# Merging the branches and routing to the experts in one stage, tile by tile

### What is the reference?

```python
# end of the mixing sub-layer
y_conv, y_rwkv = conv_branch @ p_conv, (groupnorm(y) * gn_g + gn_b + bonus) * g @ p_rwkv
y = (g_conv * y_conv + g_rwkv * y_rwkv) @ w_o                    # 512 x 1024
x = x + gt1 * rmsnorm(y, norm_mix_post)
h = rmsnorm(x, norm_ffn_pre) * (1.0 + sc2) + sh2                 # "h2" in the kernel
# routing: 64 experts in 8 groups, 4 groups and 8 experts a token
scores = sigmoid(h @ w_router)
biased = scores + b_router
grp_score = top_k(biased.reshape(n, 8, 8), 2)[0].sum(-1)
_, top_grp = top_k(grp_score, 4)
masked = where(group is in top_grp, biased, -inf)
_, idx = top_k(masked, 8)
gate = scores[idx] / sum(scores[idx]) * 2.5
# each expert: (silu(t @ we_gate) * (t @ we_up)) @ we_down for its tokens, times gate
shared = (silu(h @ ws_gate) * (h @ ws_up)) @ ws_down
x = x + gt2 * rmsnorm(routed + shared, norm_ffn_post)
```

### What does the change do?

`merge` and `route` become one function, `merge_route`, in one block. h2 stays in SBUF for the transposes (it is still stored in DRAM, for the experts' gathers). On TensorE the transposes and logits of a tile stand between output projections of later tiles, and the last two tiles' beside the first products of the shared expert. The squares of the projection are taken half by half, and the product with `gt` no longer waits for the norm. Selection (`select`) and the token tables (`tabulate`) are done tile by tile, in buffers that earlier stages have left. The loads of the first experts' weights are spread: slot 0 once the branches are projected, slots 1 and 2 after the stores of h2, slot 3 when the tables are made, the down matrices after the shared expert. The ring's slots stand on other buffers, in the order (2, 1, 0, 3). The diff, cut to its core:

```diff
-def merge(nc, w, keep, mix):
+def merge_route(nc, w, keep, mix, moe):
...
+        h2 = moe.xg
+        scratch = mix.zr[:, 6:14, :].rearrange("p a s -> p (a s)")
...
         @block.sync
...
+            sp.dma_start(wr, w["w_router"][0].rearrange("(k p) n -> p k n", p=P)).then_inc(s_wr, 16)
+            sp.dma_start(br[:, :], w["b_router"][0].rearrange("(a n) -> a n", a=1).to_broadcast([P, NE])).then_inc(s_wr, 16)
+            sp.wait_ge(s_y, RT_)
+            for j, name in enumerate(("ws_gate", "ws_up")):
+                sp.dma_start(ws[:, j, :, :], w[name][0].rearrange("(k p) n -> p k n", p=P)).then_inc(s_ws, 16)
+            sp.wait_ge(s_p, KD)
+            sp.dma_start(wsd, w["ws_down"][0].rearrange("(k p) n -> p k n", p=P)).then_inc(s_ws, 16)
+            sp.wait_ge(s_p, 2 * KD)
+            sp.wait_ge(s_pV, 2 * KD)
+            moe.load_gate_up(sp, 0, 0)
             for t in range(NT):
-                sp.wait_ge(s_x1, t + 1)
+                sp.wait_ge(s_x1, 2 * t + 2)
                 sp.dma_start(keep.x1_dram[t * P:(t + 1) * P, :], x[:, t, :]).then_inc(s_st, 16)
-            for t in range(NT):
                 sp.wait_ge(s_h2, t + 1)
-                sp.dma_start(keep.h2_dram[t * P:(t + 1) * P, :], h2(t)).then_inc(s_st, 16)
+                sp.dma_start(keep.h2_dram[t * P:(t + 1) * P, :], h2[:, t, :]).then_inc(s_st, 16)
+            moe.load_gate_up(sp, 1, 1)
+            moe.load_gate_up(sp, 2, 2)
+            sp.wait_ge(s_done, 1)
+            sp.wait_ge(s_wr, 32)
+            moe.load_gate_up(sp, 3, 3)
+            sp.wait_ge(s_dn, NT)
+            for b in range(moe.RING - 1):
+                moe.load_down(sp, b, b)
             sp.wait_ge(s_st, 16 * 2 * NT)
...
         @block.scalar
...
+            for t in range(NT):
+                out_squares(t)
+                if t == NT - 1:
+                    take_turned(t - 1)
+                x1_squares(t)
+                if t == NT - 1:
+                    score(t - 1)
+                elif t:
+                    take_turned(t - 1)
+                    score(t - 1)
+            take_turned(NT - 1)
+            sigmoid(0)
+            score(NT - 1)
...
         @block.tensor
...
+            for t in range(2):
+                for half in range(2):
+                    out_half(t, half)
+            for t in range(2, NT):
+                out_half(t, 0)
+                turn(t - 2)
+                logits(t - 2)
+                out_half(t, 1)
+            turn(NT - 2)
+            logits(NT - 2)
+            shared_up(0)
+            turn(NT - 1)
+            logits(NT - 1)
+            shared_up(1)
+            places()
+            shared_down(0)
+            shared_up(2)
+            shared_down(1)
+            shared_up(3)
+            table()
+            shared_down(2)
+            shared_down(3)
...
         @block.vector
...
+            def out_gated(t):
+                for half in range(2):
+                    dve.wait_ge(s_osq, 2 * t + half + 1)
+                    V.tensor_tensor(h2[:, t, cols(half)], bank[(2 * t + half) % 4][:, :], gt[:, cols(half)], ALU.mult).then_inc(s_og, 1)
+            def x1_made(t):
                 dve.wait_ge(s_r, 2 * t + 1)
                 for half in range(2):
+                    dve.wait_ge(s_og, 2 * t + half + 1)
+                    V.scalar_tensor_tensor(out=x[:, t, cols(half)], in0=h2[:, t, cols(half)], scalar=rstd[:, 0, t:t + 1],
+                                           in1=x[:, t, cols(half)], op0=ALU.mult, op1=ALU.add).then_inc(s_x1, 1)
+            def h2_made(t):
+                dve.wait_ge(s_x1, 2 * t + 2)
+                V.tensor_tensor(h2[:, t, :], x[:, t, :], g2row, ALU.mult).then_inc(s_xg, 1)
+                dve.wait_ge(s_xg, t + 1)
+                dve.wait_ge(s_r, 2 * t + 2)
+                V.scalar_tensor_tensor(out=h2[:, t, :], in0=h2[:, t, :], scalar=rstd[:, 1, t:t + 1], in1=shift,
+                                       op0=ALU.mult, op1=ALU.add).then_inc(s_h2, 1)
...
+            for t in range(2):
+                out_gated(t)
+                x1_made(t)
+                h2_made(t)
+            for t in range(2, NT):
+                take_turned(t - 2)
+                if t == 2:
+                    select(0)
+                out_gated(t)
+                if t == 3:
+                    take_turned(2)
+                x1_made(t)
+                h2_made(t)
+                if t == 2:
+                    tabulate(0)
+            select(1)
+            take_turned(3)
+            select(2)
+            select(3)
             hidden(0)
+            tabulate(3)
             hidden(1)
+            tabulate(1)
+            tabulate(2)
...
             hidden(2)
...
+            hidden(3)
...
-def route(nc, w, keep, moe):
...
+    order = (2, 1, 0, 3)
+    moe.gate_up, moe.low = [moe.gate_up[i] for i in order], [moe.low[i] for i in order]
```

More of the change, by code:

```diff
@@ L1331, in rwkv, with old @@
     m.reset_semaphores()
-def merge(nc, w, keep, mix):
+MAXB = NE + S * TOPK // P - 1
+NO_TOKEN, NO_ROW = 8 * S, 16 * S * TOPK
+BIG = 1e30
+def merge_route(nc, w, keep, mix, moe):
     with ExitStack() as stack:
         m = Memory(nc, stack)
[L1339 to L1346, removed]
+        p_conv, p_rwkv, w_o, x = mix.p_conv, mix.p_rwkv, mix.w_o, mix.x
+        sq, h2T = mix.tail[:, 0:RT_, :], mix.tail
+        headones, br, sums, mean_sq, rstd = mix.headones, mix.br, mix.sums, mix.mean_sq, mix.rstd
+        co, y, gates, vec = mix.co, mix.zr[:, 0:4, :], mix.gates, keep.vec
+        stat = gates[:, NZ_GATE - 3, :]
+        h2 = moe.xg
+        ws = mix.late[:, :, :, :].rearrange("p j r s -> p j (r s)").rearrange("p j (k n) -> p j k n", k=KD)
+        wsd = co[:, :, :].rearrange("p r s -> p (r s)").rearrange("p (k n) -> p k n", k=2)
+        scratch = mix.zr[:, 6:14, :].rearrange("p a s -> p (a s)")
+        spare = [0]
+        def old(*shape):
+            size = 1
+            for n in shape:
+                size *= n
+            spare[0] += size
+            assert spare[0] <= 8 * S
+            flat = scratch[:, spare[0] - size:spare[0]]
+            names = "abc"[:len(shape)]
+            if len(shape) == 1:
+                return flat
+            return flat.rearrange("p (%s) -> p %s" % (" ".join(names), " ".join(names)), **dict(zip(names, shape)))
+        wr = old(KD, NE)
+        g8 = old(NT, NG, 8)
+        scores, biased, sel, gated, left, rank = (old(NT, NE) for _ in range(6))
+        values = old(NT, NE, 3)
+        gs, top4, top8 = (old(NT, 8) for _ in range(3))
+        gleft, gmask = old(NT, NG), old(NT, NG)
+        total, over, tokf, pf, bf = old(NT), old(NT), old(3, NT), old(1), old(4)
+        before = old(P)
+        cnt, more, ends, done_, part = (old(NE) for _ in range(5))
+        toki, pi = old(NT).bitcast(I32), old(1).bitcast(I32)
+        iota_i = mix.tail[:, RT_, :].bitcast(I32)
+        early = mix.p_conv[:, :, :].rearrange("p r n -> p (r n)")
+        sig, gu = (early[:, o:o + 2 * DE].rearrange("p (a n) -> p a n", a=2) for o in (0, 2 * DE))
+        hT = early[:, 4 * DE:6 * DE].rearrange("p (a k s) -> p a k s", a=2, k=2)
@@ L1399, in _ @@
             pool.wait_ge(s_g, 3)
+            pool.iota(toki, [[P, NT]], base=0, channel_multiplier=1).then_inc(s_io, 1)
+            pool.iota(pi, [[0, 1]], base=0, channel_multiplier=1).then_inc(s_io, 1)
+            pool.iota(iota_i, [[1, S]], base=0, channel_multiplier=0).then_inc(s_io, 1)
+            pool.memset(before, 1.0).then_inc(s_io, 1)
+            pool.wait_ge(s_io, 4)
+            pool.affine_select(out=before, in_=before, compare_op=ALU.is_gt, fill=0.0, base=0, pattern=[[1, P]],
+                               channel_multiplier=-1).then_inc(s_tri, 1)
+            pool.wait_ge(s_p, 2 * KD)
+            pool.memset(moe.offsets[:, 0:1], float(NO_TOKEN)).then_inc(s_io, 1)
+            pool.memset(moe.offsets[:, 1:2], float(NO_ROW)).then_inc(s_io, 1)
             for j in range(2 * NT):
                 kind, t = j % 2, j // 2
-                pool.wait_ge(s_oA, j + 1)
+                pool.wait_ge(s_mean, j + 1)
                 pool.tensor_tensor(rstd[:, kind, t:t + 1], mean_sq[:, kind, t:t + 1], keep.power[:, 0:1],
@@ L1418, in _, with mean @@
                 act.activation(sq[:, r, :], sq[:, r, :], ACT.Exp, scale=-0.5).then_inc(s_root, 1)
-            for t in range(NT):
-                act.wait_ge(s_o, 2 * t + 2)
+            def mean(kind, t):
+                link(act.activation(mean_sq[:, kind, t:t + 1], sums[:, kind, t, 0:1], ACT.Identity, bias=sums[:, kind, t, 1:2]))
+                act.activation(mean_sq[:, kind, t:t + 1], mean_sq[:, kind, t:t + 1], ACT.Copy, scale=1.0 / D,
+                               bias=RMS_EPS).then_inc(s_mean, 1)
@@ L1421, in _, with out_squares @@
+            def out_squares(t):
                 for half in range(2):
-                    act.wait_ge(s_y, RT_)
+                    act.wait_ge(s_o, 2 * t + half + 1)
+                    if t == 0 and half == 0:
```

(190 more changed lines are left out.)

299 lines of the change are left out of this document (24 added, 275 removed).

### What does the profiler show before the change?

One profiled execution on the slowest core, in us unless ns is written; L12 is line 12 of the kernel. 1 busy time (PEld: TensorE's weight loads), 2 busy tenths in 40 slices (PEclk: granted clock), 3 DMA queues, 4 the chain that ended last, 5 costly groups with the idle time before them and its releaser, 6 DMA issues. The chain is left out here.

```text
span 1505.4 us, 18800 instructions
## 1 busy us (share of the span) xinstructions
PE 1347.4 (90%) x5795; PEld 925.1 (61%) x5795; DVE 1044.6 (69%) x1646; ACT 613.5 (41%) x928; POOL 347.5 (23%) x350
## 2 busy tenths in 40 slices
PE   5899999955499799869699999999999999999947
PEld 3577676714489544344577776776777777776713
DVE  4449999969823352325688888888887888888617
ACT  3322222152123211311465565565565665665502
POOL 0334333233000000000223233233232233232200
PEclk9899999976799899989799999999999999999969
DMA  8343633210000430193499999999999999998358
GB/s 318 132 152 128 215 121 114 82 70 1 1 1 1 190 146 14 42 358 153 149 335 355 352 354 355 351 350 351 369 390 366 340 353 353 346 358 302 137 215 350
DMA packets 85842, 341.35 MB, mean 227 GB/s; under 512 B 16983, under 2 KB 20241, under 8 KB 58661
## 3 DMA queue, kind: packets, MB, share of 16 engines
q1 hardware_dynamic: 65976, 307.07, 54.3%
q0 software_dynamic: 19584, 33.60, 6.1%
q10 hardware_dynamic: 236, 0.09, 0.0%
HBM read 334.40 MB, written 44.04 MB: 251 GB/s over the span
## 5 line engine op out<-in xcount | busy, mean ns | idle before, releaser
L2153 DVE TENSOR_TENSOR gate_up_low<-gate_up,gate_up_high 128x1024 fp32r<-128x1024 f32 x204 | 245.1, 1222 | 47.3 <-ACT gate_up_high L2044 47.3
L2125 PE MATMUL py<-down_ring,hT 128*128 128x512 f32 x544 | 250.0, 602 | 0.9 <-ACT hT L2063 0.9
L2086 PE MATMUL p_gate_up<-gate_up_high,x_hi 128*128 128x512 f32 x544 | 242.7, 446 | 5.3 <-DVE x_lo L2162 5.3
L2086 PE MATMUL p_gate_up<-gate_up_low,x_hi 128*128 128x512 f32 x544 | 216.6, 398 | 0.0
L2086 PE MATMUL p_gate_up<-gate_up_high,x_lo 128*128 128x512 f32 x544 | 216.6, 398 | 0.0
L2044 ACT ACTIVATE gate_up_high<-gate_up 128x1024 fp32r<-128x1024 f32 x204 | 204.1, 1052 | 1.0 <-issue 0.8
L2125 PEld LDWEIGHTS py<-down_ring,hT 128*128 128x128 f32 x544 | 97.9, 190 | 98.8 <-issue 98.7
L2015 POOL TENSOR_TENSOR carrier<-offsets 1x1 f32<-1x1 f32 x136 | 30.7, 225 | 533.4 <-DVE tokens L2171 486.7
L269 POOL TENSOR_TENSOR ring_lo<-ring,w_hi 128x2048 fp32r<-128x2048 f32 x19 | 91.8, 4830 | 175.4 <-ACT w_hi L310 175.4
L2086 PEld LDWEIGHTS p_gate_up<-gate_up_high,x_hi 128*128 128x128 f32 x544 | 104.0, 191 | 45.4 <-issue 21.1
L429 PE MATMUL pz<-h_hi,w_hi 128*128 128x512 f32 x304 | 123.0, 405 | 7.3 <-DVE h_lo L497 4.7
(11 more groups left out here) (363 smaller groups left out, 2030.6 us busy)
## 6 DMA issues: line engine op xcount, KB each, us to landing
down_ring<-in_we_down SPq DMA_DIRECT2D x68, 1024.0 KB, 9.7
gate_up<-in_we_gate SPq DMA_DIRECT2D x51, 1024.0 KB
gate_up<-in_we_up SPq DMA_DIRECT2D x51, 1024.0 KB
ring<-in_w_ada SPq DMA_DIRECT2D x12, 2048.0 KB, 8.2
ring<-in_w_in SPq DMA_DIRECT2D x9, 2048.0 KB, 9.2
x_again<-in_we_gate SPq DMA_DIRECT2D x17, 1024.0 KB
x_again<-in_we_up SPq DMA_DIRECT2D x17, 1024.0 KB
rows<-expert_rows SPq DMA_DIRECT2D x6, 2048.0 KB, 18.4
```

What stands on the lines that cost most here:

```text
L2086: mm = pe.matmul(pgu[u % 2][:, :], x[:, u % 2, k, :], weights, start=(k == 0 and n == 0), stop=(k == KD - 1 and n == 2))
L2125: mm = pe.matmul(py[half][:, :], hT[:, u % 2, k, :], weights[:, k, half * N:half * N + N], start=(k == 0), stop=(k == 1))
L2153: V.tensor_tensor(moe.low[u % RING][:, :, piece(i), :], moe.gate_up[u % RING][:, :, piece(i), :], exact(w_hi[:, u % 2, :, piece(i), :]), A ...
```

### What were the times without the change?

| | us |
|---|---|
| median of 3 runs | 1511.27 |
| the three runs | 1507.0, 1511.27, 2799.18 |
| profiled execution | 1507.15 |
| its span | 1505.4 |
| TensorE busy | 1347.4 (90%) |
| VectorE busy | 1044.6 (69%) |
| ScalarE busy | 613.5 (41%) |
| mean granted TensorE clock | 0.942 of full |

### Did it help?

The kernel needs nearly the same time, 0.49% less.

The changed kernel takes 1501.67 us (median of 11 runs, 1499.07 to 1506.5) against 1509.91 us for the kernel before (median of 11 runs). One of those 11 runs took 2799.18 us, far more than the others, and the ratio leaves it out. The ratio is 0.9951, with a 95% interval of 0.9933 to 0.9969: a gain of 0.5%, some 7.4 us, where 14 to 17 were forecast. The time lies inside the predicted range, the gain is about half of the forecast one. The profiled execution took 1503.62 us, its span is 1501.9 us, and the mean granted clock is 0.94.

What follows compares the result with a forecast made beforehand. TensorE was taken to set the end: 138 us became 118 of work plus 5 to 6 waiting, experts 15 us sooner, less 1 for the gather. Net 14 off 1507, 3 added for the median, stated as 1494 us, between 1486 and 1502.

Steps and rivals of the forecast that it cites:

- 14 to 17: Whole kernel: net gain of 14 us on the profiled 1507 us, with 3 more for the median's place above it.
- what fills the gap: TensorE's 16.9 us before the first transpose: three tiles transposed between later work, one 7 us shared product covering most normalisation.
- 2 were called possible: Transposes of h2: running on a warmer TensorE, they may give 2 us back.
- 5 to 6 us of waiting left in the stage: TensorE, output projection to end of routing and shared expert: 5 to 6 us of waiting beside 118 us of work.
- each tile's wait for the copy of the transposed tile: TensorE between a tile's transposes and its logits: about 0.9 us for each tile.
- The four down products: Shared expert's down products on TensorE: about 0.5 us of waiting for each.
- 1 us lost for the first gather: Start of the experts: late weight loads, 5.2 MB or 13 us, meet the first gather of rows and cost 1 us.
- The forecast's worst case: Late loads come ahead of the first gathers, TensorE waits 13 us cold, first expert blocks run at low clock: 1515 us.
- the blocks of the experts: Experts' blocks: each bound by TensorE as before, with the first down product coming well after the late loads.
- 15 us sooner to the first product of the experts: End of routing and shared expert: the experts should begin 15 us sooner.
- 118 us: TensorE's work from output projection to routing's last small product: 118 of 138 us, so about 20 idle.
- 3 for the median above it: Whole kernel: 3 us added because the median stands above the profiled 1507 us.

### Why the prediction came out at twice the gain

**Main cause of the measured gain: the gap between the two stages is gone.** TensorE waited 16.94 us between the output projection and the first transpose of h2, for the last tile's normalisation, the end of one stage, and h2's way to memory and back. In the changed kernel the waits of TensorE from the start of the output projection to the end of the shared expert sum to 9.6 us instead of 21.4. Its busy time is 117 us in both, as 2.9 us won by faster transposes and 3.4 lost to a low clock nearly cancel. With the stages merged and h2 kept on the chip, but all transposes, logits and selections left behind the projection, the kernel took 0.9938 of the time before, against 0.9951 for the whole change, and where the 16.94 us had been it waited 4.60 and 0.95. So the merging carries the gain, and the interleaving tile by tile added none as it was ordered. What the removed barrier, h2's removed way through memory and the squares taken by halves gave apart was not measured.

**Right: what fills the gap.** The forecast that one shared product would cover most of the last tile's normalisation held: the last tile's transposes begin at 661.26 us straight behind that product, without a wait. The transposes took four times 1.04 instead of 7.09 us, 2.9 back where 2 were called possible: in the kernel before they began at a granted clock of 0.50, in the changed one it was 1.00 in all four groups.

**Wrong: 5 to 6 us of waiting left in the stage; it was 9.6.** The forecast priced each tile's wait for the copy of the transposed tile at 0.9 us, from the kernel before. That is little more than the copy itself (0.69 us), and it holds only when VectorE comes to the copy at once. Four waits of 0.9 make 3.6 us; they were 0.87, 3.54, 1.47 and 0.98, together 6.9. The second tile's copy stood in VectorE's queue behind 3.7 us of token table, and TensorE waited 3.54 us. That VectorE had room on the whole was true (it was idle 3.87 us just behind the copy) and did not help, as it came to the copy only when the table that stands ahead of it in its program was done. With the copy put ahead of the table the wait was 0.87 us. The third tile's copy stood behind one product with `gt` in the same way, which is the 1.47. The four down products were put at 0.5 us of waiting each, 2 in all, and had 2.7.

**Missing from the sum: the clock inside the stage.** The forecast took the products at their length on a warm TensorE throughout. After the 3.54 us wait the granted clock stood at 0.50 for 4 us, its level of 1.2 GHz against 2.4; a projection half took 9.65 us instead of 7.09 and the logits 2.80 instead of 1.97, 3.4 us more. So the misplaced copy cost 6.1 us in this trace, more than half of it through the clock. The Trainium skill, in "TensorE: Matmul & The Clock Gate", Part 1, says of the clock that activity releases the throttle and that idling brings it back, and that the state is binary; the trace agrees at this place, with 1.00 before the wait and 0.50 after it. With the copy put first the clock fell once more later in the stage, with no wait over 1.47 us ahead, which idling alone does not account for. With the copy put first the kernel's ratio fell to 0.9912 [0.9881, 0.9944], and the stretch to the first product of the experts became 4.3 us shorter, not 6.1, as 1.7 us of low clock turned up later in the stage.

**Too small: 1 us lost for the first gather; it was 2.9.** The forecast saw that the three down matrices, asked for when the shared expert ends, would meet the first gather of rows, and counted 1 us. The gather took 7.4 us from issue to the first transpose of its rows, 4.5 in the kernel before, while the queues moved 332 GB/s. With the three matrices asked for after that transpose it took 4.5 us again and the kernel 0.9919 [0.9887, 0.9951] of the time before. The forecast's worst case, in which these loads come ahead of the first gather and the kernel takes 1515 us, had the order right and the price wrong. In the changed kernel 2.8 of the 3.1 MB had moved before the first packet of the gather ran, 4.3 us behind its issue; but the matrices had been asked for 4.15 us ahead of the gather, and the fourth gate and up pair had landed before it, so 2.9 us were lost and not 13. The Trainium skill, in "DMA: Bandwidth & Descriptors", section "Queues, rings and completion order", has each DMA engine go round the queues that have work, a packet at a time; by that rule the gather would be served among the matrices' packets. The trace does not show that, with none of its packets in those 4.3 us, and the measurement decides; what held them back is not shown.

**Right: the blocks of the experts.** From the first result to the last they take 685.5 to 685.8 us in all six kernels, and the first blocks lost nothing to late down matrices, even where these were asked for only at 720.8 us and first used at 743.9. The fourth gate and up pair, asked for at 699.5 us, had no cost that the trace shows: the queues moved nothing from 708 to 709 us, ahead of the down matrices.

**The sum.** 15 us sooner to the first product of the experts were forecast and 10.7 measured (139.9 to 129.2). The 4.3 missing are less than the 6.1 of the misplaced copy, since small terms went the other way: the work of the kernel before had been put at 118 us where it was 116.7, so that 21.4 us were idle and not 20, and the 2.9 us of the faster transposes were not in the 15, which is 138 less 118 and 5 to 6. Another 2.9 went at the gather, leaving 7.8 at the first transpose of gathered rows and 7.7 at the last result. The forecast time does not come out of its own terms: 1507 less 14 is 1493, and with 3 for the median above it 1496, not 1494. The measured 1501.67 us lies just inside the upper end of the range, 1502, with a gain about half of the one forecast. With both causes removed the kernel gains 1.1% (1492.1 us, 0.9891 [0.9859, 0.9922]), which is the size of the gain that was forecast, though 1.7 us of low clock remain in it.

### What carries over to other kernels?

A wait that is priced by the length of the copy it waits for holds only if the copying engine is free for it: when stages are interleaved, write down each in-order queue and put whatever feeds the bounding engine ahead of work that nobody waits for yet. A wait in the middle of a busy TensorE can cost as much again in slower products behind it, as 3.54 us of waiting cost 3.4 here. When loads are moved later to free a buffer, look at which small, urgent transfer they will now meet, and start them behind it if their user comes later still.

### What did the runs show of the hardware?

The clock of TensorE fell even where no long wait stood ahead. With the copy put first, the waits before the second shared product were 1.47 and 0.98 us, 11 us apart, TensorE was busy in between, and yet the granted clock was 0.68 from 655 to 660 us and the product took 8.78 us instead of 7.09; with the down matrices asked for later as well, the same product took the same 8.78. In the changed kernel the same two waits stood there and the clock was full.

Nor does the same wait bring the same slow products. The changed kernel and the one in which only the down matrices are asked for later have the same program up to the experts and the same waits for the copies (3.54 and 3.53, then 1.47 and 0.98 us). The first lost 3.4 us right behind the long wait; the second lost 1.7 there and 1.7 in the first shared product, where the clock was 0.66 from 655 to 660 us. The sum is the same, the place is not. What decides this stays open; it was not tried apart. So 1.7 us of a stretch like this cannot be forecast from the waits alone.

A gather of rows that was issued 4.15 us behind 3.1 MB of weight loads was lengthened from 4.5 to 7.4 us, and its first packet ran when 2.8 MB of the loads had moved. All three kernels with the loads in this place, the changed one, the one with the copy first and the one without interleaving, had no packet of the gather in the first 4.1 us behind its issue; without the loads it had 80 within 2.4 us.
